# Moving the output projections of eight chunks of an attention kernel into a later stage

**Profiler page.** How to read it: one execution, slowest core, us unless ns; L and a number is a source line. 1 busy time by engine, 2 the same in 40 slices (tenths; PEclk the granted TensorE clock), 3 DMA queues, 4 the chain that set the end, 5 groups by cost and what they waited for, 6 DMA issues and landing times.

```text
span 2404.0 us, 82746 instructions; the slowest of 8 cores (2395.9 to 2404.0 us)
## 1 busy us (share of the span) xinstructions
PE 2176.8 (91%) x29864; PEld 1192.0 (50%) x30224; DVE 1156.9 (48%) x2866; ACT 2108.8 (88%) x2337; POOL 650.5 (27%) x1065
## 2 busy tenths in 40 slices
PE   5878799999999999999999999998989998989886
PEld 3544445555455554555455545555555555555543
DVE  3774576666766667666775543232323232323213
ACT  3647688888888888888888999999999999999996
POOL 3781343233432344233442322020202020202000
PEclk9998899999999999999999999999999999999999
DMA  8944222222112222222212210101010101010100
GB/s 258 316 153 127 93 84 65 101 85 76 68 58 85 86 76 68 67 85 86 76 59 75 77 49 20 38 20 38 20 38 20 38 16 42 16 42 15 42 2 37
DMA packets 81573, 169.44 MB, mean 70 GB/s; under 512 B 15776, under 2 KB 36000, under 8 KB 81184
## 3 DMA queue, kind: packets, MB, share of 16 engines
q1 hardware_dynamic: 81184, 164.12, 20.9%
HBM read 120.04 MB, written 44.04 MB: 68 GB/s over the span
## 4 chain that ended last, share of the span: by engine, by line
PE 53%; ACT 25%; issue 9%; DVE 6%; POOL 4%; DMA 1%; SPq 1%; ACTq 0%; DVEq 0%; POOLq 0%; another core or an unknown queue 0%
ACT arena L862 24%; PE psum L673 17%; PE psum L699 17%; PE psum L847 4%; PE psum L810 3%; PE psum L744 2%; PE psum L785 2%; PE psum L799 2%; PE psum L820 1%; DMA ysp<-arena 1%; ACT arena L897 1%; PE psum L719 1%; DVE arena L1093 1%; DVE arena L917 1%; PE psum L829 1%
## 5 line engine op out<-in xcount | busy, mean ns | idle before, releaser
L862 ACT ACTIVATE arena<-psum 128x1024 bf16<-128x1024 f32 x2048 | 1985.4, 1056 | 179.1 <-PE psum L673 128.7
L673 PE MATMUL psum<-arena 64*128 64x256 bf16 x8192 | 814.1, 275 | 128.9 <-ACT arena L862 113.3
L699 PE MATMUL psum<-arena 128*128 128x65 bf16 x16384 | 879.2, 196 | 1.7 <-ACT arena L862 0.7
L699 PEld LDWEIGHTS psum<-arena 128*128 128x128 bf16 x16384 | 628.3, 98 | 441.4 <-issue 441.0
L673 PEld LDWEIGHTS psum<-arena 64*128 64x128 bf16 x8192 | 256.7, 94 | 578.9 <-issue 555.9
L847 PE MATMUL psum<-arena 128*128 128x512 bf16 x618 | 198.7, 380 | 10.8 <-DVE arena L1093 6.5
L1180 POOL TENSOR_SCALAR arena<-arena 128x1 f32<-128x1 f32 x96 | 21.0, 219 | 545.7 <-DVE arena L965 506.8
L1073 DVE COPY arena<-psum 128x512 f32<-128x512 f32 x96 | 66.0, 688 | 152.7 <-PE psum L810 104.6
L1202 POOL TENSOR_SCALAR arena<-arena 128x8 f32<-128x8 f32 x48 | 9.7, 202 | 470.7 <-DVE arena L1048 468.4
L810 PE MATMUL psum<-arena 128*128 128x256 bf16 x768 | 127.2, 272 | 0.1
L1150 POOL TENSOR_TENSOR arena<-arena 128x128 f32<-128x128 f32 (+1 forms) x96 | 70.4, 733 | 207.9 <-DVE arena L1055 139.6
(11 more groups left out here) (88 smaller groups left out, 2346.9 us busy)
## 6 DMA issues: line engine op xcount, KB each, us to landing
arena<-xs SPq DMA_DIRECT2D x80, 512.0 KB, 3.6
arena<-xp SPq DMA_DIRECT2D x64, 512.0 KB, 4.4
yp<-arena SPq DMA_DIRECT2D x32, 512.0 KB, 2.7
hts<-arena SPq DMA_DIRECT2D x48, 256.0 KB, 5.1
arena<-hts SPq DMA_DIRECT2D x24, 512.0 KB, 3.7
arena<-w_in SPq DMA_DIRECT2D x32, 256.0 KB, 7.6
yo<-arena SPq DMA_DIRECT2D x16, 512.0 KB, 2.6
arena<-mt SPq DMA_DIRECT2D x24, 256.0 KB, 4.4
```

Source lines behind the costliest of these rows:

```text
L673: ins = e.matmul(bank(b)[:, o:o + 256], kT[jb][64 * ab:64 * ab + 64, kt * 128:(kt + 1) * 128], qT[C % 2][64 * ab:64 * ab + 64, hp, :], sta ...
L699: ins = e.matmul(acc(H, t, ab), pT[i % 3][:, o:o + 128], vx[jb][:, kt, ab, :], start=(kt == 0 and t == 0 and ab == 0), stop=(kt == nkt(C) ...
L862: e.activation(pT[i % 3][:, 0:512 * len(g)], bank(S_BASE[i % 2], len(g)), AF.Exp, scale=0.125).then_inc(S["ex"], 1)
```

**Old kernel.**

- median of 3 runs: 2406.11 us (lowest 2404.84)
- span of the profiled execution: 2404.0 us, slowest of 8 cores (2395.9 to 2404.0)
- PE: 2176.8 us, 91%
- ACT: 2108.8 us, 88%
- DVE: 1156.9 us, 48%
- POOL: 650.5 us, 27%
- exponentials (L862 ACT): 2048, 1985.4 us busy, 179.1 us idle before them
- chain that ended last: PE 53%, ACT 25%, issue 9%

**Task.**

```python
def _mixer_layer(x, ln_w, w_in, q_norm, k_norm, w_f, b_f, w_out):
    h = _rmsnorm(x, ln_w)
    proj = jnp.einsum("bsd,de->bse", h, w_in)
    q, k, v, g_a, u_f, g_f = jnp.split(proj, SPLITS, axis=-1)
    q = _apply_rope(_rmsnorm(q.reshape(B, S, N_Q_HEADS, HEAD_DIM), q_norm), cos, sin)
    k = _apply_rope(_rmsnorm(k.reshape(B, S, N_KV_HEADS, HEAD_DIM), k_norm), cos, sin)
    v = v.reshape(B, S, N_KV_HEADS, HEAD_DIM)
    y_attn = _block_attention(q, k, v) * jax.nn.silu(g_a)
    y_four = _fourier_mix(u_f, w_f, b_f) * jax.nn.silu(g_f)   # real(fft2 over tokens, group), then w_f and b_f
    y = jnp.concatenate([y_attn, y_four], axis=-1)
    return x + jnp.einsum("bse,ed->bsd", y, w_out)
# each output: _rmsnorm(_mixer_layer(x), final_norm)
# x_prompt (8, 4096, 1024), x_sample (2, 8192, 1024); 8 query heads, 2 key heads of 64
```

**Patch.** The output projections of the prompt's chunks 8 to 15 leave the windows that follow those chunks. Their inputs (`yTa`, `yTf`) are stored to device memory (`ds`), loaded again (`dl`) into the space of the prompt's keys, and projected in the sample's windows (`deferred`), where other work is now placed by count, at most one matmul (a job part) a group, up to 123 a chunk. The Fourier jobs `fx` and `fo` become two parts each. The jobs are placed behind a unit and no longer behind a group, and one more group runs early. The division by the softmax sum is split in two steps on VectorE (`gated`, `divided`), the first of which frees the value bank. `mtb` and `y1b` have one buffer instead of two.

```diff
+N_ACC = 2
+BG = list(range(ACC + N_ACC, 8))
 UNITS = [(C, hp, kt) for C in range(NCH) for hp in range(4) for kt in range(nkt(C))]
 GROUPS = []
 _k = 0
...
-PARTS = {"tr": 2, "kv": 4, "kg": 5, "u": 8, "u4": 8, "q": 8, "ga": 8, "gf": 8, "out": 8}
+PARTS = {"tr": 2, "kv": 4, "kg": 5, "u": 8, "u4": 8, "q": 8, "ga": 8, "gf": 8, "out": 8, "fx": 2, "fo": 2}
 COST = {"tr": 225, "kv": 218, "kg": 224, "u": 216, "u4": 216, "y1": 216, "kt": 110, "q": 216, "qt": 220, "ga": 216, "gf": 218,
-        "fx": 432, "fo": 436, "yt": 220, "out": 216}
+        "fx": 216, "fo": 218, "yt": 220, "out": 216}
 
 
 def parts(*x):
+DEFERRED = [8, 9, 10, 11, 12, 13, 14, 15]
 
...
@@ -177,6 +181,7 @@
 
     B, N = 2 * (C - 1), 2 * (C + 1)
     prev, nxt = C > 0, C + 1 < NCH
+    outs = prev and C - 1 not in DEFERRED
     out = []
 
     def add(cond, *es):
@@ -188,34 +193,36 @@
     add(prev, ("yt", B))
     add(True, *parts("gf", C, 0))
     add(prev, ("yt", B + 1))
+    add(prev and not outs, ("ds", C - 1))
     add(True, ("tg", "gf", C, 0), *parts("gf", C, 1))
-    add(prev, *parts("out", B, 0))
+    add(outs, *parts("out", B, 0))
     add(True, ("eg", "gf", C, 1))
     add(nxt, *parts("q", N))
-    add(True, ("fx", C, 0))
+    add(True, *parts("fx", C, 0))
     add(nxt, ("qq", N))
     add(nxt, *parts("q", N + 1))
-    add(True, ("fx", C, 1))
+    add(True, *parts("fx", C, 1))
     add(nxt, ("qn", N), ("qq", N + 1))
-    add(prev, *parts("out", B, 1))
-    add(True, ("fo", C, 0))
-    add(prev, ("os", B))
+    add(outs, *parts("out", B, 1))
+    add(True, *parts("fo", C, 0))
+    add(outs, ("os", B))
     add(nxt, ("qn", N + 1))
-    add(prev, *parts("out", B + 1, 0), ("of", B))
-    add(True, ("fx", C, 2))
+    add(outs, *parts("out", B + 1, 0), ("of", B))
+    add(True, *parts("fx", C, 2))
     add(nxt, *parts("ga", N))
     add(nxt, ("tg", "ga", N))
-    add(True, ("fx", C, 3))
+    add(True, *parts("fx", C, 3))
     add(nxt, ("qt", N))
-    add(prev, *parts("out", B + 1, 1))
+    add(outs, *parts("out", B + 1, 1))
     add(nxt, ("eg", "ga", N))
-    add(True, ("fo", C, 1))
-    add(prev, ("os", B + 1))
+    add(True, *parts("fo", C, 1))
+    add(outs, ("os", B + 1))
+    add(nxt, ("qt", N + 1))
     add(nxt, *parts("ga", N + 1), ("tg", "ga", N + 1))
-    add(prev, ("of", B + 1))
-    add(nxt, ("qt", N + 1), ("eg", "ga", N + 1))
+    add(outs, ("of", B + 1))
+    add(nxt, ("eg", "ga", N + 1))
     if C == 0:
         k = 20
         late = []
@@ -227,6 +234,31 @@
         out = late
         assert k == 28
     return out
+
+
+ROOM = 123
+
+
+def deferred():
+
+
+    todo = []
+    for n, C in enumerate(DEFERRED):
+        B = 2 * C
+        todo += [parts("out", B, 0), parts("out", B, 1) + [("os", B)],
+                 parts("out", B + 1, 0) + [("of", B)], parts("out", B + 1, 1) + [("os", B + 1), ("of", B + 1)]]
+        if n + 2 < len(DEFERRED):
+            todo[-1] += [("dl", DEFERRED[n + 2])]
+    if todo:
+        todo[0] = [("dl", C) for C in DEFERRED[:2]] + todo[0]
+    given = {}
+    for C in range(NC_P, NCH):
+        room = ROOM - sum(cost(x) > 0 for x in window(C))
+        given[C] = []
+        while todo and (room >= 8 or C == NCH - 1):
+            given[C] += todo.pop(0)
+            room -= 8
+    return given
...
@@ -333,6 +365,63 @@
     22: parts("ga", 0) + [("wc", 17)], 23: [("tg", "ga", 0), ("qn", 1)], 24: [("eg", "ga", 0), ("qt", 0), ("wc", 18)],
     25: parts("ga", 1), 26: [("tg", "ga", 1), ("wc", 19)], 27: [("eg", "ga", 1)], 28: [("qt", 1)],
 }
+
+
+class Attention:
+
+    def __init__(self, plan):
+        self.plan, self.s, self.e, self.late = plan, 0, 0, []
+
+    def upto(self, s, e):
+
+        while self.s <= min(s, NG - 1) or self.e <= min(e, NG - 1):
+            if self.s <= min(s, NG - 1):
+                self.plan.append(("S", self.s))
+                self.s += 1
+            else:
+                self.plan.append(("E", self.e))
+                self.e += 1
+
+    def unit(self, u):
+
+        C, hp, kt = u
+        self.plan.append(("V", UNIT_NO[u]))
+        if self.late:
+            self.plan.append(self.late.pop())
+        if kt == nkt(C) - 1:
+            self.plan.append(("F", C, hp))
+            self.late = [("G", C, hp)]
+
+    def single(self, i):
+
+        self.upto(i + 2, i + 1)
+        for u in GROUPS[i]:
+            self.unit(u)
+
+    def cycle(self, i, burst, at):
+
+
+        pair_ = [g for g in (i, i + 1) if g < NG]
+        held = []
+        starts = [u for g in pair_ for u in GROUPS[g] if u[2] == 0]
+        for g in pair_:
+            if not burst:
+                self.upto(g + 2, g + 1)
+            elif g == i:
+                self.upto(i + 3, i + 1)
+                self.upto(i + 3, i + 2)
+            else:
+                self.upto(i + 3, i + 3)
+            for u in GROUPS[g]:
+                if N_ACC == 1 and starts and u == starts[-1]:
+                    rest = [n for gg in pair_ for v in GROUPS[gg] for n in [UNIT_NO[v]] if n >= UNIT_NO[u]]
+                    self.plan += held + [x for n in rest for x in at.pop(n, [])]
+                    held = []
+                self.unit(u)
+                held += at.pop(UNIT_NO[u], [])
+                self.plan += held
+                held = []
+        assert not held
 
 
 def make_plan():
@@ -357,29 +452,31 @@
-        m = inside_long(beside_long(merge(window(C), sides[C])) if C < NC_P else window(C))
-        lo, hi = GROUP_OF[C, 0, 0], GROUP_OF[C, 3, nkt(C) - 1]
+        m = inside_long(beside_long(merge(window(C), sides[C])) if C < NC_P else merge(window(C), given[C]))
+        lo, hi = UNIT_NO[C, 0, 0], UNIT_NO[C, 3, nkt(C) - 1]
         tot = float(sum(cost(x) for x in m))
         if C == 0:
-            lo = max(0, N_EARLY - 3)
-        c, span = 0.0, hi - lo - 6
-        at, done = {}, {}
+            lo = UNIT_NO[GROUPS[N_EARLY][0]] - 6
+        c, span = 0.0, hi - lo - 12
+        done = {}
+        slots, k = sum(cost(x) > 0 for x in m), 0
+        g0, g1 = GROUP_OF[C, 0, 0], GROUP_OF[C, 3, nkt(C) - 1]
         for x in m:
-            now = lo + 3 + int(c / tot * span)
+            now = lo + 6 + int(c / tot * span)
+            if C >= NC_P:
+                now = UNIT_NO[GROUPS[g0 + 3 + int(k * (g1 - g0 - 7) / slots)][-1]]
+                k += cost(x) > 0
             if x[0] in AFTER:
                 now = max([now] + [done[k] + n for k, n in AFTER[x[0]](x) if k in done])
             done[x[:-1] if x[0] in PARTS else x] = now
             at.setdefault(now, []).append(x)
             c += cost(x)
-        bg.append(at)
-    for i in range(NG):
-        if i >= N_EARLY:
-            plan.append(("A", i))
-        for at in bg:
-            plan += at.get(i, [])
-    plan += tail(NCH - 1)
+    for i in range(N_EARLY, NG, 2):
+        att.cycle(i, False, at)
+    assert not at
+    plan += att.late + tail(NCH - 1)
     return plan
 
...
+    acs = get((4, 64), F32)
     yb2 = get((2, 512), BF16)
     yTa = get((4, 256), BF16)
     yTf = [get((4, 256), BF16) for _ in range(2)]
-    mtb = [get((2, 512), BF16) for _ in range(2)]
-    y1b = [get((2, 512), BF16) for _ in range(2)]
...
@@ -812,23 +929,23 @@
                 if last_part(x):
                     ins.then_inc(S["gfm"], 1)
             elif k == "fx":
-                C, g = x[1:]
-                if g == 0:
+                C, g, b = x[1:]
+                if g == 0 and b == 0:
                     e.wait_ge(S["yl", C % 2], 32 * (C // 2 + 1))
-                ps = free(x)
-                for b in range(2):
-                    ins = e.matmul(ps, y1b[C % 2][:, b, g * 128:(g + 1) * 128], mtb[C % 2][:, b, :], start=(b == 0), stop=(b == 1))
-                ins.then_inc(S["fxm"], 1)
+                ins = e.matmul(use(x), y1b[:, b, g * 128:(g + 1) * 128], mtb[:, b, :], start=(b == 0), stop=(b == 1))
+                if last_part(x):
+                    ins.then_inc(S["fxm"], 1)
             elif k == "fo":
-                C, f = x[1:]
-                e.wait_ge(S["xT"], 4 * C + 2 * f + 2)
-                ps = free(x)
-                for gg in range(2):
-                    g = 2 * f + gg
-                    for ri in range(2):
...
                     e.wait_ge(S["wc"], 28)
-                    e.wait_ge(S["fo"], 4 * C + 4)
-                src = yTa if c8 < 4 else yTf[C % 2]
+                if C in DEFERRED:
+                    if c8 == 0:
+                        e.wait_ge(S["dl", DN[C] % 2], 16 * (DN[C] // 2 + 1))
+                    src = dy[DN[C] % 2][:, 4 * (c8 // 4):4 * (c8 // 4) + 4, :]
+                else:
+                    if c8 == 0:
+                        e.wait_ge(S["yTa"], B + 1)
+                        e.wait_ge(S["fo"], 4 * C + 4)
+                    src = yTa if c8 < 4 else yTf[C % 2]
                 ins = e.matmul(use(x), src[:, c8 % 4, t * 128:(t + 1) * 128], wo[:, c8, half * 512:(half + 1) * 512],
                                start=(c8 == 0), stop=(c8 == 7))
                 if last_part(x):
...
```

(159 more changed lines are left out.)

72 lines of the change are left out of this document (36 added, 36 removed).

**Forecast.** The prediction took TensorE to bound the prompt's attention and ScalarE the sample's: 2406 - 48 (matmuls leaving the prompt) + 8 (loss in the sample) - 5 (other edits) = 2361 us, range 2338 to 2386 us.

**Effect.** New time over old: 0.9984, so close to no change.

| | before | after |
|---|---|---|
| median of 20 runs | 2407.01 us | 2402.97 us |
| ratio, 95% interval | | 0.9984 (0.9977 to 0.9991) |

A forecast was written before the change was run, and what follows sets the result against it.

The forecast's parts named there:

- TensorE sets the pace in the prompt, ScalarE in the sample: In the prompt's attention TensorE is busy 288.08 of 300 us; in the sample's, ScalarE is busy 299.17 of 300 us.
- 48 us of matmuls leave the prompt, and nearly all of it counts: Prompt windows 9 to 15 lose 224 matmuls, 48 us, at most 67; groups at 1.08 us stay above ScalarE's 0.937.
- TensorE at its limit is idle 4%: Sample: with the prompt's 4% idle, TensorE needs 0.935 us a group, just under ScalarE's 0.937.
- 8 us lost in the sample, spread by one matmul a group: Sample: with both engines at their edge 8 us are lost; one matmul a group keeps that even.
- 5 us from the other edits, out of TensorE's waits before the scores: Prompt: split Fourier matmuls, placement between units and shorter division gain some 5 us of TensorE's 9.0 us waits per 400.
- Stores and reloads cost nothing: The DMA share of 0.08 leaves room for stores and reloads; the forecast sum has no term for them.

**Why the prediction was wrong.**

The main cause: the deferral took 48 us of matmuls out of the prompt's windows, and waits of TensorE that the projections had covered, with the slow clock that the longest of them brought, took nearly all of it back. (Window C runs from the first exponential of chunk C to that of chunk C+1. Windows 9 to 15 are the prompt's that lost 32 matmuls each; 16 is the sample's first.) With no projection deferred and every other edit kept, the kernel took 2401.85 us, no more than the 2402.97 us of the changed kernel, so the deferral itself was worth nothing. Against that kernel TensorE's busy time in windows 9 to 14 was 38.2 us shorter and its idle time 24.5 us longer; on one core its waits were 37.0 us against 12.8. And 32 useless matmuls put back in each of seven windows cost 13.7 us where their own time is 48.4. With windows 15 and 16 only reordered, the kernel took 2383.87 us, 19 us less for the same work.

- **TensorE sets the pace in the prompt, ScalarE in the sample.** Right. In the sample's steady windows a chunk took 119.8 us with the added matmuls and without them, and TensorE's waits for the exponential fell from 36.2 to 9.4 us in 400 us.
- **48 us of matmuls leave the prompt, and nearly all of it counts.** The count held, 224 matmuls, and the price of 216 ns, 6.9 us a window, nearly. "Nearly all counts" is the step that failed. It was argued from ScalarE's 0.937 us a group, the next engine's limit, as if TensorE could be held up only by another engine that is busy all the time. It was held up by latencies of engines that were half idle: copies of a PSUM bank, the reload of a single buffer, a chain of norms and rotations. Of 41.5 us in windows 9 to 14 only 13.3 came: 38.2 us of busy time went, at 199 ns a matmul, and 24.5 us of idle time came. Window 15, which should have become 6.9 us shorter, became 5.0 longer.
- **TensorE at its limit is idle 4%.** Read in the prompt before the change, and used to see whether the sample has room. There it did no harm: from 1700 to 2000 us TensorE was busy 292.52 of 300 us and ScalarE kept its pace. But the 4% was no constant. It belonged to an order of jobs in which eight matmuls without near dependencies stood between those that have them, and in the prompt, where the forecast let the removal of these count whole, it grew: from 1100 to 1200 us TensorE was idle 9.4 us after the change and 5.5 before.
- **8 us lost in the sample, spread by one matmul a group.** Near in size, wrong in place. Against the kernel with no projection deferred, windows 17 to 22 became no longer, window 16 9.4 us longer and the last one 1.8. In window 16 the query projection came straight behind the reload that it needs and waited 3.9 us for it on one core, and two query norms stood so close that VectorE waited for GpSimd and TensorE for VectorE, 3.5 us. One matmul a group evens the load; it does not put distance between a job and the one it needs.
- **5 us from the other edits, out of TensorE's waits before the scores.** Near in size, for another reason: with no projection deferred the kernel took 0.9969 of its time before (0.9957 to 0.9982), 7 us less. But on one core TensorE's waits before the scores in windows 9 to 14 were 9.4 us before and 8.3 with these edits (all its waits 13.2 and 12.8), and 4.4 us of the gain lie in windows 17 to 22, 119.8 us each and not 120.5, where ScalarE sets the pace. That the number fits is luck; which of the edits gained there was not tested.
- **Stores and reloads cost nothing.** Right for the reloads in the sample's steady windows, 119.8 us with them and without. For the stores it is not shown in full. With them moved behind the reload of the tokens the kernel took 2404.87 us, no better. With useless matmuls in place of the projections and the stores kept, windows 9 to 15 took 535.3 us, and 529.9 with the projections and no stores; VectorE's jobs differ there too, and these 5.4 us were not taken apart.
- **The clock.** The prediction had no term for it. Within each of the four long waits of windows 15 and 16 the clock fell to 1.2 GHz for 6.8 us, and for 3.8 to 6.1 us of these TensorE was at work again. When these two windows were reordered, with the same matmuls, 18.7 us went on one core: 12.9 of idle time and 5.8 of busy time, while the mean granted clock there rose from 0.94 to 0.99. So about 6 us, an estimate from these busy times, were the clock's. The Trainium skill, TensorE: Matmul & The Clock Gate, section What's actually happening, says that the throttled state is the default and that activity releases it, with only the two levels seen. The trace agrees: around a wait of 5.7 us the granted clock was 0.50 from 1352.0 to 1358.8 us and 1.00 on both sides, with TensorE at work before and behind.

Short repeated gaps are a sign by themselves. The Trainium skill, Perfetto Trace Analysis, section Optimization Strategy, says that the same gap repeating on the engine that should be saturated can mean too little SBUF or PSUM for the next tile. The trace agrees for three of the new waits: 1.4, 0.9 and 0.7 us once in every 73.4 us, at the same jobs, each for one of the two banks that are left to all work beside the attention. A third bank was not tried. With windows 15 and 16 reordered, earlier places for the short jobs brought windows 9 to 14 from 73.7 to 72.0 us; 76.1 less 6.9, 69.2 us, was not reached, and whether an order of the jobs can reach it stays open.

The forecast's idea was sound in what it counted. With both reorderings, in windows 15 and 16 and in 9 to 14, the kernel took 2372.5 and 2374.7 us beside 2410.17 before. Some 7 of these 37 us are the other edits' and the other 30 those of the deferral with the new order. The new order was not run without the deferral, so how much of the 30 us it would gain by itself is not shown. What the change lacked was a new order of what stayed.

**What to carry to other kernels.**

Before you move filler work off an engine that is "busy 96%", list what stands on both sides of it in program order and the latency between each job and the one that it needs: with few buffers the filler is what hides these, and without it they come back as waits. Price the removal as its time less those latencies, and put the remaining independent jobs into the gaps first. The receiving stage is the easier half: an engine that waits 9% of its time for a steady partner takes work at no cost, if no dependent pair is pushed together.

**What the hardware showed.**

- A wait of TensorE of 3.5 to 5.7 us cost more than itself: the clock fell to half within it, for 6.8 us, four times in two windows. In another order of the jobs, which left one of the four waits, the same matmuls were busy 5.8 us less, 183.25 and not 189.03 us.
- 224 matmuls of 512 columns, nominally 48.4 us on the engine that sets the pace, cost 13.7 us where they filled waits, and made one window 4.0 us shorter.
